# Whole-row gathers and scatters in the expert part of a transformer block

### Which function is being tuned?

```python
def moe(h, router_w, router_b, w_gate_up, b_gate_up, w_down, b_down):   # h: 512 tokens x 1024, float32
    top_v, top_i = lax.top_k(logits, TOP_K)          # 4 of 32 experts for each token
    probs = jax.nn.softmax(top_v, axis=-1)
    ...                                              # tokens sorted by expert, in blocks of 128 slots
    def expert_block(args):
        xb, e = args
        gu = xb @ w_gate_up[e] + b_gate_up[e]        # 1024 x 2048 weights of each expert
        return clamped_swiglu(gu) @ w_down[e] + b_down[e]   # 1024 x 1024
    ...
    return jnp.zeros((T, D), h.dtype).at[tok_sorted].add(y_assign)   # each result times its probability
```

### Which lines change?

Every size now gathers and scatters whole rows, one per partition: partitions 0 to 63 for size 64, 0 to 95 for size 96. The plan holds one list of row numbers for all slots, and beside it the weights in the folded arrangement, so size 64 finds two blocks and size 96 three. TensorE turns eight tiles of `size` rows, and the products and their folded layout stay as they were; ScalarE writes the parts of the folded results side by side into `yrow`.

```diff
             def gather(n, item, first=False):
                 def go(size):
-                    blocks = SIZES[size]
-                    for n_, (b, off) in enumerate(blocks):
-                        nc.gpsimd.indirect_dma_start(
-                            out=xg[:, off:off + D * b // P], out_offset=None, in_=folded(h2_rows, b),
-                            in_offset=bass.IndirectOffsetOnAxis(ap=plan_i[:, n_:n_ + 1], axis=0)) \
-                            .then_inc(gathered, 32 // len(blocks))
+                    nc.gpsimd.indirect_dma_start(
+                        out=xg[0:size, :], out_offset=None, in_=h2_rows[:, :],
+                        in_offset=bass.IndirectOffsetOnAxis(ap=plan_i[0:size, 0:1], axis=0)).then_inc(gathered, 32)
...
             def scatter(n, item, first=False):
                 def go(size):
-                    blocks = SIZES[size]
-                    for n_, (b, off) in enumerate(blocks):
-                        nc.gpsimd.indirect_dma_start(
-                            out=folded(out_rows, b),
-                            out_offset=bass.IndirectOffsetOnAxis(ap=plan_i[:, 6 + n_:7 + n_], axis=0),
-                            in_=yrow[:, off:off + D * b // P], in_offset=None, compute_op=ALU.add) \
-                            .then_inc(scattered, 32 // len(blocks))
+                    nc.gpsimd.indirect_dma_start(
+                        out=out_rows[:, :], out_offset=bass.IndirectOffsetOnAxis(ap=plan_i[0:size, 6:7], axis=0),
+                        in_=yrow[0:size, :], in_offset=None, compute_op=ALU.add).then_inc(scattered, 32)
...
                     for n_, (b, off) in enumerate(SIZES[size]):
-                        w = D * b // P
-                        last = nc.scalar.activation(yrow[:, off:off + w], YD[:, off:off + w], ACT.Copy,
-                                                    scale=plan_w[:, 6 + n_:7 + n_])
+                        w, row = D * b // P, 64 * n_
+                        for j in range(P // b):
+                            own = slice(j * b, (j + 1) * b)
+                            last = nc.scalar.activation(yrow[row:row + b, j * w:(j + 1) * w], YD[own, off:off + w],
+                                                        ACT.Copy, scale=plan_w[own, 6 + n_:7 + n_])
...
+            def plan(e, size, item, base, at, whole, of_64, of_32):
+                for n_, of_block in enumerate((whole, of_64, of_32)[:{64: 2, 96: 3, 128: 1}[size]]):
                     for t in range(T):
                         nc.vector.tensor_scalar(onehot[:, n_, t, :], of_block, pos[:, t, bass.ds(e, 1)], None,
                                                 ALU.is_equal)
...
-                nc.vector.tensor_reduce(plan_w[:, 0:2], found[:, :, 2:5], AX_X, ALU.add)
-                nc.vector.tensor_reduce(tok_f[:], found[:, :, 0:2], AX_X, ALU.add).then_inc(dve_chain, 1)
+                if size == P:
+                    nc.vector.tensor_reduce(plan_w[:, 0:1], found[:, 0:1, 2:5], AX_X, ALU.add)
+                else:
+                    nc.vector.tensor_reduce(plan_w[:, 0:2], found[:, 1:3, 2:5], AX_X, ALU.add)
+                nc.vector.tensor_reduce(tok_f[:, 0:1], found[:, 0:1, 0:2], AX_X, ALU.add).then_inc(dve_chain, 1)
                 dve.wait_ge(dve_chain, base + at + 1)
-                if size == P:
-                    last = nc.vector.tensor_copy(plan_i[:, 0:1], tok_f[:, 0:1])
-                else:
-                    for n_, (b, _) in enumerate(blocks):
-                        last = nc.vector.tensor_scalar(plan_i[:, n_:n_ + 1], tok_f[:, n_:n_ + 1], float(P // b),
-                                                       copy_no[:, n_:n_ + 1], ALU.mult, ALU.add)
-                last.then_inc(plan_ready, 1)
+                nc.vector.tensor_copy(plan_i[:, 0:1], tok_f[:, 0:1]).then_inc(plan_ready, 1)
...
             def turned_in(item):
-                        x_, y_ = (a[:, off:off + w].rearrange("p (c j n) -> p c j n", j=J, n=b) for a in (xt, YD))
+                        x_ = xt[:, off:off + w].rearrange("p (c j n) -> p c j n", j=J, n=b)
+                        y_ = YD.rearrange("p (j c n) -> p c j n", j=J, n=P)[:, :, :, 64 * n_:64 * n_ + b]
...
             def plan(item):
                 pe.wait_ge(hot_ready, item + 1)
-                for n_ in range(2):
+                for n_ in range(3):
...
             def turn_in(item):
                     pe.wait_ge(gathered, item * 32 + 32)
-                    for b, off in SIZES[size]:
-                        for c in range(KD * b // P):
-                            at = slice(off + c * P, off + (c + 1) * P)
-                            last = nc.tensor.transpose(YD[:, at], xg[:, at], ident[:])
+                    settle(pe)
+                    for k in range(KD):
+                        last = nc.tensor.transpose(YD[:, k * P:k * P + size], xg[0:size, k * P:(k + 1) * P],
+                                                   ident[0:size, 0:size])
                     last.then_inc(xg_turned, 1)
```

More of the change, by code:

```diff
@@ L190, in block_kernel @@
         slots_32 = region(8, 640, P)
-        more_64 = region(8, 1536, P)
-        more_32 = region(8, 1664, P)
-        onehot = region(8, 1024, 512).bitcast(BF16).rearrange("p (b t n) -> p b t n", b=2, t=T)
+        more_64 = region(8, 1792, P)
+        more_32 = region(8, 1920, P)
+        onehot = region(8, 1024, 768).bitcast(BF16).rearrange("p (b t n) -> p b t n", b=3, t=T)
         wTe = region(6, 1024, 512)
@@ L220, in block_kernel @@
         tile_0 = sb("tile_0", [P, T])
-        copy_no = sb("copy_no", [P, 2])
         plan_i = sb("plan_i", [P, 8], I32)
@@ L247, in block_kernel @@
         YD = SBK[:, :, :].rearrange("p b n -> p (b n)")
-        found_at = TT[:, 1008:1008 + 2 * VALS]
+        found_at = TT[:, 1008:1008 + 3 * VALS]
         arrived = [sem(f"arrived{j}") for j in range(SLOTS)]
@@ L327, in turned_at @@
             return (512 * n_, 512 * n_ + 256) if size == 64 else (0, 512)
-        def folded(rows_, b):
-            return rows_.rearrange("s (j n) -> (s j) n", j=P // b)
         def each_item(eng, body):
@@ L488, in _ @@
             link(nc.gpsimd.memset(region(8, 1024, 1024), 0.0))
-            for j in range(4):
-                link(nc.gpsimd.memset(copy_no[32 * j:32 * j + 32, 0:1], float(j // 2)))
-                link(nc.gpsimd.memset(copy_no[32 * j:32 * j + 32, 1:2], float(j)))
             link(nc.gpsimd.iota(iota_e, pattern=[[1, E]], base=0, channel_multiplier=0,
@@ L964, in _ @@
             be = [P, T, E]
-            dve.wait_ge(pool_made, 19)
+            dve.wait_ge(pool_made, 11)
             link(nc.vector.tensor_copy(ones_b[:], ones[:]))
@@ L1031, in _ @@
             dve.wait_ge(counts_there, 1)
-            def plan(e, size, item, base, at, slots=None):
-                blocks = SIZES[size]
-                for n_, (b, _) in enumerate(blocks):
-                    of_block = slots[b] if slots is not None else {128: slots_128[:, 0:P], 64: slots_64, 32: slots_32}[b]
+            def plan(e, size, item, base, at, whole, of_64, of_32):
+                for n_, of_block in enumerate((whole, of_64, of_32)[:{64: 2, 96: 3, 128: 1}[size]]):
                     for t in range(T):
@@ L1043, in plan @@
                 found = found_at.rearrange("p (b c) -> p b c", c=VALS)
-                nc.vector.tensor_reduce(plan_w[:, 0:2], found[:, :, 2:5], AX_X, ALU.add)
-                nc.vector.tensor_reduce(tok_f[:], found[:, :, 0:2], AX_X, ALU.add).then_inc(dve_chain, 1)
-                dve.wait_ge(dve_chain, base + at + 1)
-                if size == P:
-                    last = nc.vector.tensor_copy(plan_i[:, 0:1], tok_f[:, 0:1])
-                else:
-                    for n_, (b, _) in enumerate(blocks):
-                        last = nc.vector.tensor_scalar(plan_i[:, n_:n_ + 1], tok_f[:, n_:n_ + 1], float(P // b),
-                                                       copy_no[:, n_:n_ + 1], ALU.mult, ALU.add)
-                last.then_inc(plan_ready, 1)
+                if size == P:
[3 more added lines that the diff above has]
+                nc.vector.tensor_reduce(tok_f[:, 0:1], found[:, 0:1, 0:2], AX_X, ALU.add).then_inc(dve_chain, 1)
+                dve.wait_ge(dve_chain, base + at + 1)
+                nc.vector.tensor_copy(plan_i[:, 0:1], tok_f[:, 0:1]).then_inc(plan_ready, 1)
             PLAN_0 = made[0]
-            by_rows(dve, load(dve, C_AT, S), lambda size: plan(0, size, 0, PLAN_0, 0))
+            by_rows(dve, load(dve, C_AT, S), lambda size: plan(0, size, 0, PLAN_0, 0, slots_128[:, 0:P], slots_64,
+                                                               slots_32))
             made[0] += 1
@@ L1190, in plan_item @@
                 settle(dve)
-                slots = {128: slots_128[:, bass.ds(nb * P, P)], 64: more_64, 32: more_32}
-                by_rows(dve, n, lambda size: plan(e, size, item, base, at + 1, slots=slots))
```

(2 more changed lines are left out.)

### What does the profiler show before the change?

How to read it: one execution, slowest core, us unless ns; L and a number is a source line. 1 busy time by engine, 2 the same in 40 slices (tenths; PEclk the granted TensorE clock), 3 DMA queues, 4 the chain that set the end, 5 groups by cost and what they waited for, 6 DMA issues and landing times.

```text
span 1515.5 us, 26332 instructions
## 1 busy us (share of the span) xinstructions
PE 1379.8 (91%) x8012; PEld 689.1 (45%) x8013; DVE 505.4 (33%) x1482; ACT 243.5 (16%) x408; POOL 129.0 (9%) x141
## 2 busy tenths in 40 slices
PE   6999999999489999999999899899989989887786
PEld 6997666679323433444443333333333333322222
DVE  5734443433523222222243232322322332223222
ACT  5422555221201000000010000100000000000000
POOL 1000001000011001000010101101011110100001
PEclk9999999999689999999999999999999999988888
DMA  9340032225467669999999999999999999999995
GB/s 308 100 129 29 14 98 87 81 87 222 181 245 291 257 253 399 379 393 351 413 353 415 411 414 403 409 417 409 415 411 411 407 410 415 410 410 413 416 415 187
DMA packets 94048, 464.91 MB, mean 307 GB/s; under 512 B 8488, under 2 KB 32968, under 8 KB 44856
## 3 DMA queue, kind: packets, MB, share of 16 engines
q1 hardware_dynamic: 81440, 434.14, 71.2%
q0 software_dynamic: 11696, 29.65, 7.4%
q10 hardware_dynamic: 872, 0.57, 0.1%
HBM read 449.23 MB, written 15.09 MB: 306 GB/s over the span
## 4 chain that ended last, share of the span: by engine, by line
DMA 42%; PE 26%; issue 2%; DVE 1%; SPq 1%; DVEq 0%; POOL 0%; ACT 0%; POOLq 0%; ACTq 0%
DMA ring<-in_w_gate_up_dram 22%; DMA ring<-in_w_down_dram 20%; PE PJ L1496 16%; PE SBK L1496 8%; PE TT L1549 1%; PE TT L1629 1%; DVE work L1141 0%; SPq L406 0%; SPq L353 0%; DVEq L353 0%; DVE work L1130 0%; SPq L403 0%; DVE work L1170 0%; DVE work L1172 0%; PE TT L1469 0%
## 5 line engine op out<-in xcount | busy, mean ns | idle before, releaser
L1496 PE MATMUL PJ<-ring,work 128*64 128x512 f32 (+2 forms) x3264 | 629.2, 538 | 73.1 <-DMA ring<-in_w_gate_up_dram 54.0
L1496 PEld LDWEIGHTS PJ<-ring,work 128*64 128x64 f32 (+2 forms) x3264 | 207.0, 134 | 423.7 <-issue 338.2
L1496 PE MATMUL SBK<-ring,work 128*64 128x512 f32 (+2 forms) x1632 | 297.3, 522 | 1.4 <-DVE work L1179 1.4
L1496 PEld LDWEIGHTS SBK<-ring,work 128*64 128x64 f32 (+2 forms) x1632 | 105.8, 132 | 188.9 <-issue 174.1
L1141 DVE COPY work<-PJ 128x256 f32<-128x256 f32 (+1 forms) x66 | 29.5, 489 | 288.3 <-PE PJ L1496 288.3
L524 POOL DMA_INDIRECT out_dram<-work,plan_i x42 | 66.2, 1577 | 616.5 <-issue 349.2
L735 ACT ACTIVATE work<-PJ 128x256 f32<-128x256 f32 (+1 forms) x66 | 25.4, 436 | 434.5 <-PE PJ L1496 434.5
L753 ACT ACTIVATE work<-SBK,plan_w 128x512 f32<-128x512 f32 (+2 forms) x42 | 27.7, 681 | 354.0 <-PE SBK L1496 354.0
L509 POOL DMA_INDIRECT work<-h_rows,plan_i x44 | 44.2, 1005 | 381.6 <-issue 208.6
L1284 PE MATMUL PJ<-w_hi,hT_hi 128*128 128x256 f32 x256 | 73.4, 287 | 0.0
L1284 PE MATMUL PJ<-w_lo,hT_hi 128*128 128x256 f32 x256 | 73.1, 286 | 0.0
(11 more groups left out here) (239 smaller groups left out, 1259.7 us busy)
## 6 DMA issues: line engine op xcount, KB each, us to landing
ring<-in_w_gate_up_dram SPq DMA_DIRECT2D x256, 1024.0 KB, 7.7
ring<-in_w_down_dram SPq DMA_DIRECT2D x128, 1024.0 KB, 7.4
raw<-in_w_in_dram SPq DMA_DIRECT2D x18, 1024.0 KB, 8.5
raw<-in_w_out_dram SPq DMA_DIRECT2D x4, 1024.0 KB, 6.6
work<-in_x_dram SPq DMA_DIRECT2D x4, 512.0 KB, 5.2
raw<-in_w_branch_b_dram SPq DMA_DIRECT2D x2, 1024.0 KB, 5.7
work<-rel_rows POOLq DMA_DIRECT2D x8, 256.0 KB, 4.1
raw<-in_w_branch_a_dram SPq DMA_DIRECT2D x2, 1024.0 KB, 5.5
```

Source lines behind the costliest of these rows:

```text
L1496: ins = mm(dst[j * b:(j + 1) * b, off + col:off + col + n], lhs[:, off + c * P + j_in * b:off + c * P + (j_in + 1) * b], w[:, j * W + col: ...
```

### How fast was the old version?

| What | Value |
|---|---|
| Time, median of 3 (lowest to highest) | 1517.74 us (1517.22 to 1518.24) |
| Profiled execution: its time, its span | 1517.29 us, 1515.5 us |
| Busy in the span | PE 91%, PEld 45%, VectorE 33%, ScalarE 16%, GpSimd 9% |
| Moved by DMA | 464.91 MB in 94048 packets |
| Chain that ended last | DMA 42%, PE 26% |

### What did the forecast say?

DMA was taken to bound the expert part, TensorE close behind. Some 10 of 14 us saved DMA time arrive, less 2 us of TensorE and tail: 1517.7 - 8, about 1509.5 us, range 1494 to 1522 us.

### Did it help?

Change in run time: +1.6%.

The changed kernel takes 1541.73 us (median of 4 runs, 1540.7 to 1542.6) against 1517.48 us before on the same chip: a ratio of 1.0161 with a 95% interval of 1.0144 to 1.0179, so some 24 us slower. 1509.5 us was forecast.

What follows compares the result with a forecast made beforehand.

Steps and rivals of the forecast that it cites:

- the gathers' cost was taken as their bytes and packets: Expert part: bytes of gathers and scatters stay the same, their packets get fewer; an item of 64 goes from 128 to 64.
- 5,568 packets less, and 14 us (7 to 23) of DMA time removed with them: Gathers and scatters of sizes 64 and 96: 42 x 64 + 18 x 160 packets less; some 10 us expected to arrive.
- The fixed cost of 20 to 66 ns per packet: Software queue's packets: fixed part between 20 ns (weight queue's) and 145 - 79 = 66 ns.
- That an accumulating packet might cost nothing more per byte: Scatters in the software queue: condition on the 66 ns upper bound of the fixed part, with weights at 36 ns per KB.
- DMA does bound the late items: Expert part: 16 DMA engines nearly always busy streaming 12 MB of weights per item, TensorE close behind; its 54.0 us wait caps gain.
- ScalarE's results: Expert items: about 0.7 to 2 us more than 0.69 and 1.05 us, hidden except at the last item, about 1 us.
- TensorE's added work: Turning eight narrow tiles and finding three blocks, not two: an estimated 0.5 us per item, hidden where DMA leads.
- The way to the slower side that was named: Scatter's cost per byte, little DMA time saved, TensorE's 0.5 us exposed in about half of 33 items: 1524 us; slower 0.18.

### Why was the prediction wrong?

**The main cause.** The gathers of sizes 64 and 96 used to spread over all 128 partitions and now fill 64 or 96 of them, and the weights stream through the same ways into SBUF. Three weight transfers of 1 MB that meet a gather of 64 rows took 7.94 us before and 9.02 us after, while undisturbed ones took 7.30 us in both. With the same whole rows placed in partitions 32 to 95, the step took 7.91 us. With that, and size 96 in partitions 16 to 111, the last 23 of the 33 items, where DMA leads, took 723.1 us, where the changed kernel takes 740.1 and the kernel before 722.0; with the rows of size 64 alone moved they took 725.7 us. Rows in partitions 64 to 127 (8.96 us a step) and in 16 to 79 (8.83 us) were as bad as 0 to 63. 18.1 of the 23.2 us between the two profiled executions lie in those 23 items.

The Trainium skill describes this on the page "SBUF — State Buffer", in "Door 1: The DMA port swizzle": one of 16 ports serves two groups of four partitions that lie 32 apart, and partitions 0 to 63 reach only eight of the ports. The traces agree: by that map 64 rows put at most 4 on a port from partition 32 on (7.91 us), and 8 on a port from 0, 16 or 64 on (8.83 to 9.02 us).

**Step that failed: the gathers' cost was taken as their bytes and packets, and where the rows land was left out.** The forecast said that the bytes stay the same and the packets get fewer, so that DMA only gains. It had no term for the partitions that a transfer writes. 256 KB at the undisturbed 3 MB in 7.30 us (431 GB/s) are 0.61 us if spread evenly, and the gather did cost 7.94 - 7.30 = 0.64 us before. On half of the ways it would be 1.22 us; measured were 1.5 to 1.7 us. The diff says `xg[0:size]`; asked that way, doubling the 0.64 us would have forecast more than half of it.

**Step that was mis-sized: 5,568 packets less, and 14 us (7 to 23) of DMA time removed with them.** The software queue lost 11,696 - 8,688 = 3,008 packets in the whole kernel: 20 x 64 + 9 x 160 = 2,720 packets of data, all of them of scatters, and 288 of 4 bytes that end a transfer. The gathers were in packets of 4 KB already. The fixed cost of 20 to 66 ns per packet was read off mean packet times of two queues; the scatter's own packets, 176 ns for 2 KB and 327 ns for 4 KB, give 2 x 176 - 327 = 25 ns, which lies in that range. So 2,720 x 25 ns / 16 engines is some 4 us, an estimate, in place of 14. That an accumulating packet might cost nothing more per byte did not hold either: 4 KB took 327 ns in a scatter and 159 ns in a gather that is spread over all 128 partitions.

The Trainium skill, on "DMA: Bandwidth & Descriptors", "Why small descriptors are slow", gives a fixed cost of about 3 cycles per packet beside one cycle for every 32 bytes. An estimate from that page is 67 cycles for 2 KB and 131 for 4 KB, so 2% saved per byte. The trace shows 7% for the scatter's packets (327 for 352 ns), more than that estimate.

**Steps that held, or erred little.** DMA does bound the late items. The scatter, as many bytes from the same 64 partitions, cost the weights nothing more (8.45 for 8.47 us), and with the folded scatter of size 64 put back alone the DMA-led items took 739.7 us, as changed. ScalarE's results take 0.7 and 2.2 us more, as estimated, and only the last is exposed. TensorE's added work was taken as 0.5 us per item and is about 0.15 us (turning 0.66 to 0.71 us, plan 0.36 to 0.46 us). Up to the tenth scatter, where TensorE leads, the changed kernel lost 2.4 us.

**The way to the slower side that was named** was the scatter's cost per byte and TensorE's extra work, 1524 us. It was right that the scatter's packets cost mostly by the byte (one of 4 KB takes 93% of the time of two of 2 KB) and saved little, but it had no term that makes DMA slower than before, and so stopped 18 us short.

**What stays open.** 2.7 us lie behind the last scatter (10.05 us to the end before, 12.7 after); putting the folded scatter back left it at 12.7 us, so it isn't the scatter's shape, and in both kernels the last scatter's packets had ended about 4.5 us after its issue. The kernel with size 64 in partitions 32 to 95 and size 96 in 16 to 111 still took 1528.81 us, 12.8 us more than the kernel before: 9.5 us of the 13.0 between the profiled executions lie ahead of the tenth scatter, where it had a granted clock of 0.94 and the changed kernel 0.96. That DMA engines were loaded unevenly by the change does not fit the trace: the 64 packets of a gather start in four rounds of 16 before and after, and the engines are busy throughout while the rate falls from 426 to 300 GB/s. That the way which fills up is a port of SBUF is seen in no trace, but it fits every placement that was run.

### What carries over to other kernels?

Where DMA bounds a stage, ask of every small transfer beside the stream which partitions it writes: here the stream over 128 partitions ran at the pace of its fullest way. If 64 rows must be whole, put them in partitions 32 to 95, not 0 to 63; here an offset and the turning of 32 more partitions took the gather's step from 9.02 to 7.91 us, though the whole kernel stayed slower than the folded one (1532.37 against 1516.24 us). Count packets in the trace and not in the program: what the program named as 128 rows of 2 KB was 64 packets of 4 KB. Do not read a fixed cost per packet off the mean times of queues in a saturated stretch, which mix packets of different kinds; compare packets of one kind, or look for a step of the chain with and without the packets in question.

### What did the runs show of the hardware?

- A contiguous range that straddles partition 64 isn't enough: 32 to 95 gave steps of 7.91 us, 16 to 79 gave 8.83 us, and 96 rows in 16 to 111 gave 8.99 us, hardly less than the 9.26 us in 0 to 95.
- Reading is not like writing: a gather into 64 partitions cost the weights 1.5 to 1.7 us, not 0.64, while an accumulating scatter out of 64 partitions cost 1.15 us, as it did out of 128 (1.17 us).
- A gather that fills some ways more than others slows all 16 engines: its packets of 4 KB took 206 to 224 ns where it was 159, and the 8 KB weight packets beside it up to 544 ns where it was 309.
- Between 2 KB and 4 KB the size of a packet mattered little: 176 and 327 ns for an accumulating scatter, 7% less per byte. The accumulating scatter's packet of 4 KB took twice as long as a gather's (327 and 159 ns).
- TensorE's granted clock, 0.96 or 0.94 over 400 to 700 us, went with 7 us between kernels with almost the same instructions, and one kernel's own runs lay 9 us apart (1523.71 us, and a median of 1532.37) with granted clocks of 0.963 and 0.956.
